# Hybrid conformer and attention block: full-row Toeplitz matmuls, output bias by VectorE, transposes by DMA from the second channel mixer on

**Trace summary.** How to read it: one execution, slowest core, us unless ns; L and a number is a source line. 1 busy time by engine, 2 the same in 40 slices (tenths; PEclk the granted TensorE clock), 3 DMA queues, 4 the chain that set the end, 5 groups by cost and what they waited for, 6 DMA issues and landing times.

```text
span 1959.0 us, 30683 instructions; the slowest of 8 cores (1940.2 to 1959.0 us)
## 1 busy us (share of the span) xinstructions
PE 1798.1 (92%) x9908; PEld 921.9 (47%) x10088; DVE 1089.6 (56%) x2413; ACT 731.7 (37%) x1597; POOL 112.2 (6%) x206
## 2 busy tenths in 40 slices
PE   8999997666676999999999999999999999999997
PEld 5555556543333444444444444444444444444443
DVE  6565665465544554664566476646645664653442
ACT  6454541144532343333334343433333343432210
POOL 1000100000000000000000000000000000000000
PEclk9999996588888999999999999999999999999999
DMA  8568643885018988843554474447435643644542
GB/s 190 123 166 210 182 129 127 281 216 160 6 27 125 204 198 235 235 142 108 171 184 129 109 235 140 124 135 230 143 110 155 200 129 107 210 129 124 193 145 102
DMA packets 188874, 307.00 MB, mean 157 GB/s; under 512 B 117846, under 2 KB 152200, under 8 KB 169383
## 3 DMA queue, kind: packets, MB, share of 16 engines
q1 hardware_dynamic: 183231, 272.14, 45.8%
q0 software_dynamic: 4768, 31.66, 9.8%
q10 hardware_dynamic: 720, 1.23, 0.2%
HBM read 254.25 MB, written 65.10 MB: 163 GB/s over the span
## 4 chain that ended last, share of the span: by engine, by line
PE 77%; DMA 7%; DVE 6%; issue 4%; ACT 3%; SPq 2%; POOL 1%; DVEq 0%; ACTq 0%; POOLq 0%
PE pair L684 13%; PE pair L657 13%; PE pair L668 12%; PE pair L407 10%; PE pair L546 5%; PE pair L563 5%; DMA arena<-arena 2%; PE pair L526 2%; PE pair L524 2%; PE pair L500 2%; PE pair L390 2%; PE pair L470 2%; DVE small L1064 2%; PE pair L532 2%; ACT arena L837 1%
## 5 line engine op out<-in xcount | busy, mean ns | idle before, releaser
L657 PE MATMUL pair<-arena 128*128 128x512 bf16 x1369 | 330.0, 380 | 3.8 <-DVE arena L1149 1.6
L668 PE MATMUL pair<-arena 128*128 128x512 bf16 x1378 | 329.3, 379 | 1.7
L684 PE MATMUL pair<-arena 128*128 128x512 bf16 x1371 | 317.8, 379 | 2.1 <-issue 0.2
L1108 DVE TENSOR_TENSOR arena<-pair,arena 128x512 f32<-128x512 f32 x192 | 129.3, 689 | 221.5 <-PE pair L526 78.3
L1064 DVE TENSOR_REDUCE small<-pair 128x1 f32<-128x384 f32 (+1 forms) x256 | 128.6, 544 | 204.4 <-PE pair L473 204.0
L795 ACT ACTIVATE arena<-pair,small 128x384 bf16<-128x384 f32 (+1 forms) x256 | 144.7, 570 | 228.1 <-DVE small L1068 227.2
L831 ACT ACTIVATE arena<-arena 128x1024 bf16<-128x1024 f32 x87 | 92.0, 1058 | 358.0 <-DVE arena L1108 335.8
L910 ACT ACTIVATE arena<-pair 128x512 f32<-128x512 f32 x176 | 104.7, 595 | 302.5 <-PE pair L657 243.9
L407 PE MATMUL pair<-arena 128*128 128x512 bf16 (+1 forms) x997 | 214.1, 356 | 2.6 <-DVE arena L1005 1.2
L657 PEld LDWEIGHTS pair<-arena 128*128 128x128 bf16 x1408 | 136.9, 98 | 162.0 <-issue 3.6
L668 PEld LDWEIGHTS pair<-arena 128*128 128x128 bf16 x1408 | 135.3, 98 | 151.9 <-issue 0.3
(11 more groups left out here) (116 smaller groups left out, 1985.3 us busy)
## 6 DMA issues: line engine op xcount, KB each, us to landing
arena<-s_gu SPq DMA_DIRECT2D x77, 1024.0 KB, 5.0
arena<-x SPq DMA_DIRECT2D x64, 512.0 KB, 7.6
arena<-s_wd SPq DMA_DIRECT2D x28, 1024.0 KB, 5.0
out<-arena SPq DMA_DIRECT2D x32, 512.0 KB, 8.3
arena<-w_gate_up POOLq DMA_DIRECT2D x11, 1024.0 KB, 11.0
s_gu<-arena SPq DMA_DIRECT2D x11, 1024.0 KB, 8.8
arena<-s_wd SPq DMA_DIRECT2D x14, 768.0 KB, 4.3
s_y<-arena SPq DMA_DIRECT2D x4, 2058.0 KB
```

The source lines that it names most:

```text
L657: i = pe.matmul(bank[2 * (c % 2)][:], w4[:, 0, k, (c % 2) * P:(c % 2 + 1) * P], hTf[:, k, :], start=(k == 0), stop=(k == KC - 1))
L668: i = pe.matmul(bank[2 * (c % 2) + 1][:], w4[:, 1, k, (c % 2) * P:(c % 2 + 1) * P], hTf[:, k, :], start=(k == 0), stop=(k == KC - 1))
L684: i = pe.matmul(bank[t][:], actT[:, c, t * P:(t + 1) * P], w3[:, c - c0, :], start=(c == 0), stop=(c == NFC - 1))
L1108: dve.tensor_tensor(xa, bk[:], xa, ALU.add).then_inc(done, 1)
```

**Starting point.**

- median of 3 runs: 1965.37 us (1958.94 to 1967.7)
- profiled execution, time: 1959.99 us
- its span on the slowest core: 1959.0 us (cores 1940.2 to 1959.0)
- granted TensorE clock, mean of that core: 0.960
- TensorE matmuls, busy: 1798.1 us, 92% of the span
- VectorE, ScalarE, GpSimd busy: 56%, 37%, 6%
- chain that ended last: TensorE 77%, DMA 7%, VectorE 6%

**Task.**

```python
h = rms_norm(x, g_mix);  u = h @ W_in + b_in          # 1024 -> 1792: value | gate | q | k | v
y_conv = silu(layer_norm(depthwise_conv31(value * sigmoid(gate)) + b_dw))
y_attn = windowed_gqa(rope(q), rope(k), v, sink)      # 8 q heads, 2 kv heads, |i-j| <= 128
x = x + (concat(y_conv, y_attn) @ W_out + b_out)
x = x + memory_cross_attention(rms_norm(x), rms_norm(mem))   # 4 heads, 256 memory tokens
x = x + swiglu(rms_norm(x))                           # the channel mixer, 1024 -> 2816 -> 1024
out = rms_norm(x, g_final)
```

**Patch.** There are three parts. The Toeplitz matmuls contract over 128 rows, of which 97 are zero, where they contracted over 31; their two operands are loaded by the SyncE queue and converted by ScalarE, and the zero fills that VectorE did first are GpSimd's now. The output bias is held on all 128 partitions and added to the tile of x by VectorE ahead of the residuals (`biased`), and the matmul that added it in PSUM is gone. TensorE does the transposes of tiles 6 to 8 of the windowed attention and of tiles 4 to 7 of the memory attention, with a timing table of their own; DMA does the others as before.

```diff
-    bout_pad = sb("bout_pad", [P, D], BF16)
+    bout = sb("bout", [P, D], BF16)
+    band32 = view(V0 + 4.5, F32, 256)
...
-    NLP = 6
-    NMP = 4
+    NLP = 9
+    NMP = 8
...
-    KW = dict(out=0, r1=1, sq=2, var=3, xn=4, tr=4, cp=5, sc=6, mx=7, ex=9, nm=9, pt=10, pc=11, mo=15, r2=16)
+    KW = dict(out=0, r1=1, sq=2, var=3, xn=4, tr=4, cp=5, sc=6, mx=7, ex=9, nm=9, pt=11, pc=11, mo=13, r2=14)
+    KD = dict(out=0, r1=1, sq=2, var=3, xn=4, tr=4, cp=5, sc=6, mx=7, ex=9, nm=9, pt=10, pc=None, mo=15, r2=16)
...
         def toeplitz(i):
             if i >= 4:
                 wpe.wait_ge(*tz_sem(i - 4))
-            wpe.wait_ge(c_wh, 1)
-            wpe.wait_ge(d_band, 16)
+            wpe.wait_ge(c_wh, 3)
...
-                o = pe.matmul(pairs[i % 4][:, 256 * t:256 * t + 256], band[0:31, 97 - t0 - t:97 - t0 - t + P],
-                              wh[0:31, 256 * (i % 2):256 * (i % 2) + 256], start=True, stop=True)
+                o = pe.matmul(pairs[i % 4][:, 256 * t:256 * t + 256], band[:, 97 - t0 - t:97 - t0 - t + P],
+                              wh[:, 256 * (i % 2):256 * (i % 2) + 256], start=True, stop=True)
...
         def out_proj(n, u):
...
-            pe.matmul(bk[:], ones_pad[:], bout_pad[:, c], start=True, stop=False)
             for k in range(4):
-                pe.matmul(bk[:], ymc[g % 2][:, k, t * P:(t + 1) * P], WO[:, k, c], start=False, stop=False)
+                pe.matmul(bk[:], ymc[g % 2][:, k, t * P:(t + 1) * P], WO[:, k, c], start=(k == 0), stop=False)
...
# TensorE, ScalarE and VectorE, in the windows
-                    chain(n, k, KW)
+                    chain(n, k, KD if n >= NMP else KW)
-                    att(n, k, AD)
+                    att(n, k, AD if n >= NLP else AW)
...
# ScalarE, at its start
+        wact.wait_ge(c_wh, 1)
+        wact.wait_ge(d_wdw, 32)
+        act.activation(wh[0:31, :], wst[0:31, :], AF.Copy, scale=0.5).then_inc(c_wh, 1)
+        act.copy(band, band32).then_inc(c_wh, 1)
...
# VectorE
+        def biased(n):
+            xa = xr[n % NXR]
+            wdve.wait_ge(d_mask, 32)
+            wdve.wait_ge(d_xr[n % NXR], 16 * (n // NXR + 1))
+            dve.tensor_tensor(xa, xa, bout[:], ALU.add).then_inc(x_b, 1)
...
-                wdve.wait_ge(d_xr[n % NXR], 16 * (n // NXR + 1))
+                wdve.wait_ge(x_b, n + 1)
...
-        dve.memset(bpad, 0.0)
-        dve.memset(bout_pad[:], 0.0)
-        dve.memset(zero, 0.0).then_inc(c_zer, 1)
+        dve.memset(wh, 0.0).then_inc(c_wh, 1)
         dve.memset(mhalf, -0.5)
-        dve.memset(Tw[:, 512 * WS:512 * WS + 32], 0.0)
-        for k in range(2):
-            dve.memset(qks[k], 0.0)
...
-        wdve.wait_ge(d_wdw, 16)
-        dve.tensor_scalar(wh[0:31, :], wst[0:31, :], 0.5, None, ALU.mult).then_inc(c_wh, 1)
...
+        biased(0)
...
+            if s_ in (5, 13, 21, 40):
+                biased((5, 13, 21, 40).index(s_) + 1)
...
+                if w + 1 < NG and hb in (8, 18, 34, 50) and 4 * w + 5 + (8, 18, 34, 50).index(hb) < NB:
+                    biased(4 * w + 5 + (8, 18, 34, 50).index(hb))
...
# GpSimd
-        pool.dma_start(out=band, in_=band_d).then_inc(d_band, 16)
...
+        pool.memset(bpad, 0.0).then_inc(c_zer, 1)
+        pool.memset(zero, 0.0).then_inc(c_zer, 1)
+        pool.memset(Tw[:, 512 * WS:512 * WS + 32], 0.0)
+        for k in range(2):
+            pool.memset(qks[k], 0.0).then_inc(c_zer, 1)
...
-        pool.dma_start(out=bout_pad[0:1, :], in_=b_out_d.unsqueeze(0)).then_inc(d_mask, 16)
+        pool.dma_start(out=bout[:], in_=b_out_d.partition_broadcast(P)).then_inc(d_mask, 16)
...
# SyncE
         sp.dma_start(out=wst[0:31, :], in_=w_dw_d).then_inc(d_wdw, 16)
+        sp.dma_start(out=band32, in_=band_d).then_inc(d_wdw, 16)
...
-                    if k == KW["pt"]:
+                    if k == KD["pt"] and n >= NMP:
                         m_turn(n)
...
-                    if k == AD["pt"]:
+                    if k == AD["pt"] and n >= NLP:
                         p_turn(n)
-                    if k == AD["ld"] and n + 2 < NB:
+                    if k == (AD if n >= NLP else AW)["ld"] and n + 2 < NB:
                         qkv_load(n + 2)
```

More of the change, by code:

```diff
@@ L206, in build_program @@
     PmT = view(197.625, BF16, KC, P)
-    d_wdw, d_band, d_idn, d_mask, d_vec, d_gfin, d_bin, d_bdw = (
-        sem(n) for n in ("d_wdw", "d_band", "d_idn", "d_mask", "d_vec", "d_gfin", "d_bin", "d_bdw"))
+    d_wdw, d_idn, d_mask, d_vec, d_gfin, d_bin, d_bdw = (
+        sem(n) for n in ("d_wdw", "d_idn", "d_mask", "d_vec", "d_gfin", "d_bin", "d_bdw"))
     d_win = [sem("d_win%d" % k) for k in range(KC // 2)]
@@ L246, in build_program @@
     d_pt, d_mp = sem("d_pt"), sem("d_mp")
-    o_mm, o_add = sem("o_mm"), sem("o_add")
+    x_b, o_mm, o_add = sem("x_b"), sem("o_mm"), sem("o_add")
     m_sq, m_var, m_pow, m_xn, m_tr, m_hT, m_sc, m_max, m_neg, m_exp, m_rec, m_nrm, m_pt, m_cp, m_mm, m_add = (
@@ L517, in out_proj @@
             wpe.wait_ge(d_wo, 16)
-            wpe.wait_ge(d_mask, 32)
             bk = mix.take(o_add, 2 * n + u + 1)
@@ L771, in a_qk_copy @@
         def a_qk_copy(n):
-            wact.wait_ge(c_pad, 2)
+            wact.wait_ge(c_zer, 4)
             wact.wait_ge(a_qk, n + 1)
@@ L1036, in a_rope @@
             wdve.wait_ge(d_qst[n % 2], 16 * (n // 2))
+            wdve.wait_ge(c_zer, 4)
             vo = qks[n % 2][:, 768:960].rearrange("p (a d) -> p a d", a=3)[:, 0:3:2, :]
@@ L1514, in sp_program @@
             x_load(n)
-        wsp.wait_ge(c_zer, 1)
+        wsp.wait_ge(c_zer, 2)
         sp.dma_start(out=s_v[0:15, :], in_=zero[0:15, :]).then_inc(d_zero, 16)
```

**Estimate beforehand.** VectorE's 25 copies were to bound the Toeplitz stage and TensorE, over 95% busy, the mixer windows. The terms 11 + 12 - 3 + 15 = 35 us gave 1930 us, 8 in 10 between 1910 and 1950.

**After the run.** New time over old: 0.9906, so faster.

The changed kernel takes 1944.36 us (median of 4 runs, 1942.43 to 1946.71) where the kernel before takes 1962.46 us in the comparison: 0.9906 of it, with a 95% interval of 0.9877 to 0.9935. It is 18 us faster. Forecast were 1930 us, 35 us faster; the time lies in the stated range and the gain is half of what was added up.

What follows compares the result with a forecast made beforehand.

Steps and rivals of the forecast that it cites:

- Toeplitz stage, forecast 11 us: Setup: matmuls on all 128 rows at the higher clock leave 25 VectorE copies as the bound; counted as 11 us gained.
- 12 us for the copies: Setup: VectorE idles 0.48 us in each of 25 copy cycles; the faster matmuls remove that, 12 us less.
- 2 us for the start: Setup: ScalarE's setup lets the Toeplitz stage begin perhaps 2 us before 7.76 us.
- 2 us for the first projections: Projections behind the Toeplitz stage: they begin slow, eight in 3.62 us; the higher clock saves 2 us.
- Transposes in the first window, forecast 15 us: First window: TensorE's 20.8 and 2.4 us waits for transposes by DMA go, against some 9 us of cost; net 15 us.
- 9 us against the gain: First window: 104 added TensorE transposes and waits on copies cost some 9 us.
- The fear that the first transpose by DMA is slow wherever it stands: Way to be slower: the long transpose wait moves to the next window; part of a combined case giving 1980 us.
- Bias, forecast 12 us saved less 3 us lost: Mixer windows: 64 bias matmuls at 0.22 us are 14 us, 12 outside latency-bound steps; 32 VectorE adds lose 3 us.
- the 3 us in its sum: Mixer windows: 32 VectorE adds of about 1.28 us mostly use idle time; some come ahead of the residuals, losing 3 us.
- VectorE waiting for x as a way to be slower: Way to be slower: VectorE, later with its adds and waiting for x, holds up the mixer's banks; combined case 1980 us.

**Why the forecast gain was twice the measured one.**

The changed kernel is 18 us faster, 1944.4 against 1962.5 us. Two parts gained about what was forecast or more. The third, the bias, was to save 9 us net and cost about 10: six adds, held by late loads of x, made TensorE wait in windows 1 to 6, which took 1074.0 us with all adds on VectorE and 1062.6 us with the bias on TensorE. The time fell in the stated range because the range was wide enough for this miss, not because the bias was understood.

- **Toeplitz stage, forecast 11 us: right, a little large.** The forecast was that matmuls over 31 rows, at 0.216 us for 256 columns, run at the 1.2 GHz level, that matmuls over 128 rows bring the 2.4 GHz level, and that the copies out of PSUM then bound the stage. The first projection matmul came 9.6 us earlier, and with 31 rows put back alone the stage was 10 us longer again and the kernel took 1957.7 us. The mechanism held, but the number is closer than its terms: they were 12 us for the copies, 2 us for the start and 2 us for the first projections, 16 in all, counted as 11 for the doubt whether the clock would come. It came, and the stage itself became 10 us shorter, not 12, with TensorE waiting 3.9 us in all for ScalarE's copies. The two small terms failed. TensorE began at 8.5 us, later than the 7.8 us before, where 2 us earlier was expected: ScalarE waited until 6.1 us for its operand, then loaded its function table for 1.28 us. And the first eight projections took 3.48 us, still slow: TensorE had waited 1.37 and 1.24 us for copies just before, and the clock, at full speed from 36 to 45 us, was down to half. The granted clock, in the share of 2.4 GHz, is the first number after the engines in these lines of the changed kernel (stretch, length, busy time of each engine, clock, DMA share, GB/s).

```profile
45.20:47.00 1.80, 1.80 (x6) 0.70 (x6) 0.57 (x2) 0.44 (x1) 0.55 (x1) 0.53 0.86 263
47.00:48.70 1.70, 1.70 (x6) 0.62 (x5) 0.00 (x0) 0.71 (x1) 0.00 (x0) 0.50 0.22 87
48.70:50.00 1.30, 1.30 (x11) 1.00 (x10) 1.22 (x3) 0.00 (x0) 0.00 (x0) 0.98 0.92 211
```

  The Trainium skill, page "TensorE: Matmul & The Clock Gate", Part 1, says that the throttled clock is the default and that activity releases it; the trace of the changed kernel agrees, with copies 1.71 us apart at first and 1.15 us (6.88 / 6) from the second on. By the row "Small-K matmuls (K<128)" of the table in the same page of the Trainium skill, one matmul on 32 rows takes as long as one on 128. At the same clock the traces agree: the first matmuls on 128 rows went at 0.214 us each (eight between copies 1.71 us apart), those on 31 rows at 0.215 us. The rows made the difference only through the clock: 33.6 us of matmuls on 31 rows without a break did not bring the higher level.

- **Transposes in the first window, forecast 15 us: right, too small.** TensorE waited 22 us there for transposes by DMA, one of which landed 28 us after its issue. The window became 23 us shorter on the slowest core and 18 us on the median one, and with these transposes put back on DMA alone the kernel took 1965.5 us, 21 us more. The forecast set 9 us against the gain for TensorE's own transposes and for waits on their copies; such waits hardly appear. The fear that the first transpose by DMA is slow wherever it stands was wrong: in the second window the memory attention's first one lands in under 5 us.

- **Bias, forecast 12 us saved less 3 us lost: wrong, and the reason for the shortfall.** The 12 us were right: with the bias back on TensorE, eight matmuls made window 0 1.7 to 2.0 us longer on every core. The step that failed reads: VectorE has idle time in the windows, so adds ahead of the residuals cost 3 us. They cost some 21 us in windows 1 to 6 (the 11.4 us that these windows lost against the bias on TensorE, and the 9.9 us that 46 matmuls less should have saved). The idle time was there, and an add took the expected 1.22 us. But VectorE, as the traces show, takes its instructions in the program's order, and the add is the first one that needs the tile of x. For the tiles of these windows that load is issued only when the output of an earlier tile has been stored from the same buffer. VectorE came to six of the adds before their loads had landed, in three cases before they were even issued, and stood still 47.1 us in six windows; before the change it waited 25.3 us for x, behind the work that now has to wait. The residual of the previous tile, the final scaling and the mixer's gating waited behind the add, and PSUM banks and normalised tiles came late. TensorE's waits in windows 1 to 6 grew from 17.9 to 34.3 us, and behind three of them the granted clock fell to half, for 13.7 us in all. These windows took 1074.0 us, against 1060.5 before, with fewer matmuls. The forecast had named VectorE waiting for x as a way to be slower, but the 3 us in its sum held no wait for a load.

  With the whole bias back on TensorE the kernel took 1934.5 us. With six of 32 tiles back on TensorE it took 1927.8 us. With all adds on VectorE, but these six placed behind the two residuals that wait for the same x, it took 1931.1 us. The last run settles it: the place of the wait cost 13 us (windows 1 to 6 took 1053 to 1058 us on its eight cores, against 1063 to 1074 with the adds in front). The six adds themselves make up the other 3 us, which is within the runs' spread.

So the measured gain is, by the runs that undo one part each, 13 us for the rows (two runs, 10 us by the timeline), 21 us for the transposes, and -10 us for the bias. The sum, 24 or 21 us, is a little over the measured 18 us, and the stages vary by as much: the input projection, with the same instructions everywhere, took 247.9 to 254.4 us on the slowest cores of these traces, and 244 to 250 us on the eight cores of one execution of the changed kernel. Whether the five adds ahead of window 0 cost anything stays open. The stretch from the first output projection to window 0 was 5 us longer than before (128.8 against 123.6 us), but only 2.9 us longer than with the whole bias on TensorE (125.9 us), less than that variation.

**What to carry to other kernels.**

Before moving work to an engine that is idle for 40% of its time, look at what the moved instruction waits for, and at what stands behind it in that engine's order: one early wait on a late load holds everything behind it, and idle time elsewhere does not pay for it. Put the instruction behind the one that waits for the same data already. And compare the pitch of matmuls with both levels of the clock: a stage that ran at half pace although TensorE had no gaps was worth 10 us here, nearly as much as all the bias matmuls taken out of the fast stages (12 us).

**What the runs showed of the hardware.**

In the kernel before, the granted clock is shown as 1.00 for the whole Toeplitz stage, while 256 columns took 0.216 us and the 512 columns behind them 0.43 us (3.62 us for eight, less the last one's overhang). Those are the paces of 1.2 GHz. The trace has no record of the clock until its first change, to full speed, at 59.7 us; with 31 rows put back it comes at 60.7 us, in the changed kernel at 11.2 us. Until then full speed is shown, so at the start of a trace the pitch is the better witness.

In these traces a matmul's own duration goes with the clock, and hardly with the rows. With 31 rows the median is 413 ns, and 143 ns for its weight load. With 128 rows the first dozen took 418 ns, and 147 ns for the weight load, and those behind the change of the clock 272 and 98 ns:

```profile
L391 PE MATMUL pair<-arena x12: 372/418/418, 8.5 to 10.8; 128*128 128x256 bf16 x12
L391 PE MATMUL pair<-arena x53: 269/272/273, 11.8 to 19.0; 128*128 128x256 bf16 x53
```

A transpose by DMA that lands in 3.1 us at the median landed in 28.1 us in the window where weights are cast and kept.
